# The output weights split in heads 1 to 4 and kept in DRAM; the output product three tiles behind the attention

## The diff under test

w_out is split in heads 1 to 4, two slices of 128 rows in each head: SyncE loads a raw slice in step j = 1 or 4 into columns 1024 to 2047 of the first plane of p_all (unused while tiles are short), ScalarE makes its high part and VectorE its low part at the end of step j = 2 or 5 in the other two planes, and SyncE stores both parts in the new DRAM tensor w_out_parts in step j = 3 or 6. The high parts are loaded back into the ring of u in steps 13 to 15 of head 6 and step 0 of head 7, slice by slice as the projections free it; the low parts in steps 0 and 1 of head 7. No engine splits w_out in head 7 any more. OUT0 is 3: step j of head 7 makes output tile j - 3, and three tiles are left after the attention. The last head's result isn't stored in o_dram: the transposes take their last 128 columns from o_sum in SBUF. The staging places of the MLP's factors move by one tile.

```diff
-OUT0 = 4
+OUT0 = 3
+W_OUT_HEADS = (1, 2, 3, 4)
...
+def split_w_out(h, j, first):
+    return 2 * (h - W_OUT_HEADS[0]) + (j - first) // 3 if h in W_OUT_HEADS and j in (first, first + 3) else None
...
+    w_out_raw = p_all[:, 0, D:2 * D]
+    w_out_split = p_stage[:, 1:3, D:2 * D]
...
     def dve_output(dve, a):
-        if a >= 2:
+        if a >= ALL - NT + 2:
+            dve.wait_ge(o_turned, 2 * ((a - 2) % NT) + 2)
+        elif a >= 2:
             dve.wait_ge(o_stored[par], 16 * (a // 2))
...
     def high_w_out(act, kt):
-        if kt == 0:
-            act.wait_ge(proj_half, 2 * ALL)
-        act.wait_ge(w_out_loaded[kt // HALF], 16 * HALF)
-        act.activation(w_out_hi[:, kt, :], w_out_raw[:, kt, :], ACT.Copy).then_inc(w_out_hi_set, 1)
+        act.wait_ge(w_out_raw_loaded, 16 * (kt + 1))
+        if kt:
+            act.wait_ge(w_out_stored, 32 * kt)
+        act.activation(w_out_split[:, 0, :], w_out_raw, ACT.Copy).then_inc(w_out_hi_set, 1)
...
+    def store_w_out(sp, kt):
+        sp.wait_ge(w_out_lo_set, kt + 1)
+        for part in range(2):
+            sp.dma_start(w_out_parts[part, kt], w_out_split[:, part, :].bitcast(F32)).then_inc(w_out_stored, 16)
+
+    def load_w_out(sp, part, kt):
+        w = (w_out_hi, w_out_lo)[part]
+        sp.dma_start(w[:, kt, :].bitcast(F32), w_out_parts[part, kt]).then_inc(w_out_loaded, 16)
...
# load_o
-        a = ALL - NT + t if t < NT - 2 else ALL - 2 * NT + t
-        cols = slice(0, D if t < NT - 2 else D - HD)
+        a = ALL - 2 * NT + t
+        cols = slice(0, D - HD)
# pe_turn_o
-                if t >= NT - 2 and kt == KT - 1:
+                if kt == KT - 1:
                     pe.wait_ge(o_normed, ALL - NT + t + 1)
                     rows = o_sum[:, t % 2, :]
# pe_product
-                pe.wait_ge(w_out_lo_set, KT)
+                if t == 0:
+                    pe.wait_ge(w_out_loaded, 16 * 2 * KT)
# sync, head 7
-            if a >= 2:
+            if 2 <= a < ALL - NT + 2:
                 store_output(sp, a - 2)
# gpsimd, small_step
-            if h == H - 1 and j <= 3:
-                low_w_out(pool, 2 * j)
-                low_w_out(pool, 2 * j + 1)
# scalar, small_step
-            if h == H - 1 and 1 <= j <= 3:
-                high_w_out(act, 2 * j)
-                high_w_out(act, 2 * j + 1)
+            kt = split_w_out(h, j, 2)
+            if kt is not None:
+                high_w_out(act, kt)
# vector, small_step
+            kt = split_w_out(h, j, 2)
+            if kt is not None:
+                low_w_out(dve, kt)
```

More of the change, by code:

```diff
@@ L193, in stage_places @@
             group = (0, 1, 8, 9, 10)
-        elif t < 7:
+        elif t < 8:
             group = (0, 1, 2, 3)
-        elif t < NT - OUT0:
+        elif t < 12:
             group = (0, 1, 2, 3, 4, 5)
@@ L220, in staged_through @@
     return sum(STAGE[i // 2, o][0] == place for i in range(t + 1) for o in made_with(i))
+def split_w_out(h, j, first):
+    return 2 * (h - W_OUT_HEADS[0]) + (j - first) // 3 if h in W_OUT_HEADS and j in (first, first + 3) else None
 def attention_engines(nc, ctx, x, norm1_g, w_in, q_g, k_g, lambdas, w_out, sub_g, norm2_g, o_dram, u_dram,
-                      h_dram, u_ops, at, banks, mlp):
+                      h_dram, u_ops, w_out_parts, at, banks, mlp):
     def sb(name, shape, dt=F32):
@@ L248, in attention_engines @@
     w_out_lo = at("w_out_lo", [P, KT, D], F32R, 32)
-    w_out_raw = at("w_out_raw", [P, KT, D], F32, 32)
     g2_row = at("g2_row", [P, D], F32, 160)
@@ L356, in attention_engines @@
     o_stored = [sem("o_stored0"), sem("o_stored1")]
-    w_out_loaded = [sem("w_out_loaded0"), sem("w_out_loaded1")]
-    w_out_hi_set, w_out_lo_set = sem("w_out_hi_set"), sem("w_out_lo_set")
+    w_out_raw_loaded, w_out_hi_set, w_out_lo_set = sem("w_out_raw_loaded"), sem("w_out_hi_set"), sem("w_out_lo_set")
+    w_out_stored, w_out_loaded = sem("w_out_stored"), sem("w_out_loaded")
     g2_loaded = sem("g2_loaded")
@@ L598, in act_exp @@
                 act.wait_ge(combined, a)
+            if m == 0 and t == BIG and a // NT in W_OUT_HEADS:
+                act.wait_ge(w_out_stored, 64 * (a // NT - W_OUT_HEADS[0] + 1))
             for tile, plane, place in ((BIG, 0, 8), (BIG, 1, 10), (BIG + 1, 0, 9)):
@@ L721, in load_u, with load_raw_w_out @@
           .then_inc(u_loaded[n % US], 16)
+    def load_raw_w_out(sp, kt):
+        if kt:
+            sp.wait_ge(w_out_lo_set, kt)
+        sp.dma_start(w_out_raw, w_out[kt * P:(kt + 1) * P, :]).then_inc(w_out_raw_loaded, 16)
     def high_w_out(act, kt):
-        if kt == 0:
-            act.wait_ge(proj_half, 2 * ALL)
-        act.wait_ge(w_out_loaded[kt // HALF], 16 * HALF)
-        act.activation(w_out_hi[:, kt, :], w_out_raw[:, kt, :], ACT.Copy).then_inc(w_out_hi_set, 1)
+        act.wait_ge(w_out_raw_loaded, 16 * (kt + 1))
+        if kt:
+            act.wait_ge(w_out_stored, 32 * kt)
+        act.activation(w_out_split[:, 0, :], w_out_raw, ACT.Copy).then_inc(w_out_hi_set, 1)
     def low_w_out(engine, kt):
         engine.wait_ge(w_out_hi_set, kt + 1)
-        engine.tensor_tensor(w_out_lo[:, kt, :], w_out_raw[:, kt, :], w_out_hi[:, kt, :].bitcast(F32),
-                             ALU.subtract).then_inc(w_out_lo_set, 1)
+        engine.tensor_tensor(w_out_split[:, 1, :], w_out_raw, w_out_split[:, 0, :].bitcast(F32), ALU.subtract)\
+            .then_inc(w_out_lo_set, 1)
+    def store_w_out(sp, kt):
[5 more added lines that the diff above has]
+        sp.dma_start(w[:, kt, :].bitcast(F32), w_out_parts[part, kt]).then_inc(w_out_loaded, 16)
     def o_row(t):
@@ L1013, in sync @@
                 load_weights(sp, h + 2, range(4))
+            kt = split_w_out(h, j, 1)
+            if kt is not None:
+                if j == 1:
+                    sp.wait_ge(p_turned, groups_through(a - 2))
+                load_raw_w_out(sp, kt)
+            kt = split_w_out(h, j, 3)
+            if kt is not None:
+                store_w_out(sp, kt)
+            place = a - (ALL - NT - US + 1)
+            if 0 <= place < US:
+                if place == 0:
+                    sp.wait_ge(w_out_stored, 32 * KT)
+                sp.wait_ge(proj_half, 2 * (ALL - US + place + 1))
+                for kt in (2 * place, 2 * place + 1):
+                    load_w_out(sp, 0, kt)
             if h == H - 1 and j < 2:
@@ L1019, in sync @@
                 for kt in range(j * HALF, (j + 1) * HALF):
-                    sp.dma_start(w_out_raw[:, kt, :], w_out[kt * P:(kt + 1) * P, :])\
-                      .then_inc(w_out_loaded[j], 16)
+                    load_w_out(sp, 1, kt)
             t = output_tile(h, j)
@@ L1024, in sync @@
                 store_h(sp, t - 1)
-            if t >= -1:
+            if h == H - 1 and j == 1:
+                load_o(sp, 0)
+                load_x(sp, 0)
+            if t >= 0:
                 load_o(sp, t + 1)
-            if t >= -1:
                 load_x(sp, t + 1)
@@ L1062, in sync @@
         for par in range(2):
-            sp.wait_ge(o_stored[par], 16 * (ALL // 2 - 1))
+            sp.wait_ge(o_stored[par], 16 * (ALL - NT) // 2)
     def gpsimd(pool):
@@ L1198, in first_step @@
                 act_turned_qk(act, n - 1)
-            if n >= ALL:
-                high_w_out(act, 0)
-                high_w_out(act, 1)
         def small_step(a, n, nb):
@@ L1377, in small_step @@
         def small_step(a, n, nb):
-            t = output_tile(*split(a))
+            h, j = split(a)
+            t = output_tile(h, j)
             dve_max(dve, a, 0, 0)
@@ L2185, in build_program @@
     h_dram, o_dram = scratch[0], scratch[1]
+    w_out_parts = nc.dram_tensor("w_out_parts", [2, KT, P, D], F32).ap()
     u_dram = nc.dram_tensor("u_scratch", [NT, P, 2 * D], F32).ap()
@@ L2203, in build_program @@
             [a_lambda_q1, a_lambda_k1, a_lambda_q2, a_lambda_k2], a_w_out[0], a_subln_g, norm2_g, o_dram, u_dram,
-            h_dram, u_ops, at, banks, mlp)
+            h_dram, u_ops, w_out_parts, at, banks, mlp)
         mlp_parts = mlp_engines(nc, ctx, h_dram, mlp_w1[0], mlp_w2[0], out[0], at, banks, mlp, last_tile)
```

## The computation

```python
def diff_attention(h, w_in, q_g, k_g, lq1, lk1, lq2, lk2, sub_g, w_out, lambda_init):
    q, k, v = jnp.split(h @ w_in, 3, axis=-1)
    q, k = rms_norm(q per 64, q_g), rms_norm(k per 64, k_g)
    lam = exp(sum(lq1 * lk1)) - exp(sum(lq2 * lk2)) + lambda_init
    # per block of 128 query rows, keys of this 64-row chunk and all earlier ones
    s = einsum('bqhmd,bshmd->bhmqs', qi, k) * scale      # m: the two maps
    p = softmax(where(mask, s, -inf))
    o = einsum('bhqs,bshe->bqhe', p[:, :, 0] - lam * p[:, :, 1], v)
    o = rms_norm(o, sub_g) * (1.0 - lambda_init)         # per head, 128 wide
    return o.reshape(B, S, 1024) @ w_out

def reference(...):
    h = x + diff_attention(rms_norm(x, norm1_g), ...)
    u = rms_norm(h, norm2_g)
    return h + square(relu(u @ mlp_w1)) @ mlp_w2
```

## The kernel as it stood

| | before |
|---|---|
| median of three runs | 2809.66 us |
| profiled execution, own time | 2807.01 us |
| profiled execution, span | 2805.2 us |
| TensorE busy | 2724.4 us (97%) |
| VectorE busy | 1897.3 us (68%) |
| ScalarE busy | 1500.1 us (53%) |
| GpSimd busy | 1076.3 us (38%) |
| mean granted TensorE clock | 0.993 |

### Its profile

One profiled execution on the slowest core, in us unless ns is written; L12 is line 12 of the kernel. 1 busy time (PEld: TensorE's weight loads), 2 busy tenths in 40 slices (PEclk: granted clock), 3 DMA queues, 4 the chain that ended last, 5 costly groups with the idle time before them and its releaser, 6 DMA issues.

```text
span 2805.2 us, 42849 instructions
## 1 busy us (share of the span) xinstructions
PE 2724.4 (97%) x14784; PEld 2373.0 (85%) x14784; DVE 1897.3 (68%) x2726; ACT 1500.1 (53%) x2987; POOL 1076.3 (38%) x956
## 2 busy tenths in 40 slices
PE   7999999999999999979999999999999999999999
PEld 7998989989898999967887788888888888888887
DVE  6777787777778787775776666555555555666655
ACT  5666666666666666664554444444444444344443
POOL 5633424243433424331000354444343444444443
PEclk9999999999999999989999999999999999999999
DMA  8742424243242423223455996666667976666663
GB/s 263 263 146 84 163 97 152 95 147 116 95 153 85 162 97 128 98 87 140 154 184 182 352 371 239 236 237 254 269 244 280 361 282 234 234 233 238 236 236 131
DMA packets 181808, 544.09 MB, mean 194 GB/s; under 512 B 14736, under 2 KB 88208, under 8 KB 136592
## 3 DMA queue, kind: packets, MB, share of 16 engines
q1 hardware_dynamic: 180016, 541.25, 52.9%
q10 hardware_dynamic: 1632, 0.79, 0.1%
HBM read 470.81 MB, written 71.17 MB: 193 GB/s over the span
## 4 chain that ended last, share of the span: by engine, by line
PE 82%; issue 7%; DVE 5%; ACT 3%; DMA 2%; POOL 1%; SPq 0%; ACTq 0%; POOLq 0%; DVEq 0%
PE banks L2163 21%; PE banks L2139 21%; PE banks L421 17%; PE banks L666 5%; PE banks L563 4%; PE banks L565 4%; PE banks L638 4%; PE banks L825 2%; PE banks L668 2%; PE banks L513 2%; DVE mx L582 1%; ACT p_all L605 1%; DMA u<-u_factors 1%; DVE p_all L627 1%; ACT pt_hi L647 1%
## 5 line engine op out<-in xcount | busy, mean ns | idle before, releaser
L2139 PE MATMUL banks<-u,w 128*128 128x512 f32 x2688 | 614.6, 390 | 3.6 <-issue 2.1
L421 PE MATMUL banks<-w_hi,u_ring 128*128 128x384 f32 x2048 | 590.4, 348 | 12.1 <-DVE u_ring L1315 4.0
L2139 PEld LDWEIGHTS banks<-u,w 128*128 128x128 f32 x2688 | 505.4, 188 | 109.8 <-issue 3.7
L2163 PE MATMUL banks<-w,a_hi 128*128 128x512 f32 x1792 | 551.9, 389 | 1.6 <-issue 1.1
L1905 POOL TENSOR_TENSOR w<-w_raw,w 128x1024 fp32r<-128x1024 f32 x96 | 245.2, 2568 | 553.2 <-ACT w L1954 278.2
L605 ACT ACTIVATE p_all<-banks,bias 128x1024 f32<-128x1024 f32 (+7 forms) x384 | 331.7, 866 | 182.9 <-DVE bias L585 116.3
L2163 PEld LDWEIGHTS banks<-w,a_hi 128*128 128x128 f32 x1792 | 336.3, 188 | 72.1 <-issue 2.4
L421 PEld LDWEIGHTS banks<-w_hi,u_ring 128*128 128x128 f32 x2048 | 376.5, 189 | 17.4 <-issue 11.4
L2163 PE MATMUL banks<-w,a_lo 128*128 128x512 f32 x896 | 348.6, 389 | 0.0
L451 POOL TENSOR_TENSOR qk_rs<-qk_var,minus_half 128x4 f32<-128x4 f32 x128 | 129.5, 1011 | 564.7 <-DVE qk_var L445 564.7
L421 PE MATMUL banks<-w_lo,u_ring 128*128 128x384 f32 x1024 | 344.9, 337 | 0.0
(11 more groups left out here) (151 smaller groups left out, 4730.1 us busy)
## 6 DMA issues: line engine op xcount, KB each, us to landing
u<-u_factors SPq DMA_DIRECT2D x224, 1024.0 KB, 9.4
u_ring<-u_scratch SPq DMA_DIRECT2D x112, 1024.0 KB, 5.2
w_raw<-in_mlp_w SPq DMA_DIRECT2D x128, 512.0 KB, 6.7
u_scratch<-u_ring SPq DMA_DIRECT2D x16, 1024.0 KB, 4.9
u_factors<-q_hi SPq DMA_DIRECT2D x23, 512.0 KB, 4.3
u_factors<-q_lo SPq DMA_DIRECT2D x23, 512.0 KB, 4.4
w_raw<-in_a_w_in SPq DMA_DIRECT2D x90, 128.0 KB, 4.6
p_all<-in_x SPq DMA_DIRECT2D x16, 512.0 KB, 5.7
```

The source lines that it names most:

```text
L421: last = pe.matmul(proj[:, 0:3 * HD], u[:, part, kt, :], w[:, kt, :], start=(kt == 0 and part == 0 and w is w_hi), stop=(kt == KT - 1 and ...
L2139: last = pe.matmul(banks[:, UP_BANKS[p] + f, :], w[:, 2 * k2 + k, f * P:(f + 1) * P], u[:, :, part, k, :], start=(STARTS[p] and k2 == 0 an ...
L2163: last = pe.matmul(banks[:, DOWN_BANKS[p] + t, :], a[:, p % 2, f, t * P:(t + 1) * P], b[:, f, :], start=(STARTS[p] and f == 0 and a is a_h ...
```

## Expected

TensorE was taken to bound the kernel, starved only in steps 0 to 3 of head 7. About 10 us gained there, less 1 us for splits and 0 to 1 us for MLP loads, was netted as 2809.7 - 9.7 = 2800.0 us, range 2793 to 2806.

## Measured

Change in run time: +0.54%.

The changed kernel took 2822.81 us (median of six runs, 2819.32 to 2825.45) against 2807.88 us for the kernel before (six runs): a ratio of 1.0054, 95% interval 1.0042 to 1.0065. It is 15 us slower; the forecast was 9 to 10 us faster.

A forecast was written before the change was run, and what follows sets the result against it.

The forecast's parts named there:

- a gain of about 10 us in head 7: Head 7: about 5 us from steps 1 and 2, about 3.5 us from step 3, another 1 to 2 us from small waits.
- 1 us for splitting w_out in the early heads: Heads 1 to 4: eight splits at ends of short steps cost 1 us in all, as TensorE hardly waits there.
- 0 to 1 us for the start of the MLP: MLP start: loads of first weights and factors start one tile nearer to their use, costing 0 to 1 us.
- the inference that TensorE hardly waits in these heads: Heads 1 to 4: since TensorE hardly waits, splits of about 1 us on ScalarE and 1.3 on VectorE cost 1 us together.
- The strongest contrary way: Heads 1 to 4 splits delay TensorE 1.3 us each, MLP starts late: 2812 us; chance of over 0.2% slower 0.06.
- Steps 1 and 2: Head 7: each shrinks from about 7 us by 2 to 3 us, about 5 us in all, without splits and GpSimd's subtraction.
- The wait of 3.6 us in step 3: Head 7, step 3: the first product now stands in front of the values, so a wait of about 3.5 us goes.

## Review

### Why the prediction was wrong

**What was forecast.** 2800 us, range 2793 to 2806: a gain of about 10 us in head 7, against 1 us for splitting w_out in the early heads and 0 to 1 us for the start of the MLP. The kernel took 2822.81 us against 2807.88 us. The terms of the forecast, 9.5 to 10.5 us less 1 us and less 0 to 1 us, give a gain of 7.5 to 9.5 us; it wrote 9 to 10.

**The main cause: the splits in the early heads cost 18 us, not 1.** The eight splits in heads 1 to 4 (ScalarE makes the high part of a slice of w_out, VectorE the low part, at the end of a short step) lengthened these heads by 18.2 us. With ScalarE's and VectorE's splitting operations left out, and all their transfers kept, that loss was 0.4 us and the kernel took 2803.5 us. The step that failed was the inference that TensorE hardly waits in these heads (12.1 us in 1078), so there must be room for 1 us on ScalarE and 1.3 us on VectorE. That TensorE seldom waits says nothing of how much later the others may be before it does. In a short step VectorE's maximum, ScalarE's exponentials and high part, VectorE's low part, and TensorE's products of them follow one another, and VectorE had no gap between o_sum and the next maximum. The split put 2.64 us in there (1.42 us waiting for ScalarE in the same step, 1.22 us its own), and the step grew by 2.0 us in step 3 and 1.7 us in step 6. The spare room was some 0.6 to 0.9 us, the difference of these numbers. With VectorE's half moved one step later, so that it waited for nothing, the heads lost 9.2 us in the profiled execution (2815.99 us), and the kernel's median was 2811.73 us. The steps with ScalarE's half alone were as long as before. VectorE's half took 1.7 us there in place of 1.22, with GpSimd at work beside it. Of the 18.2 us, 1.6 us are one step of head 2 in which TensorE's granted clock fell.

**The strongest contrary way was named and underpriced.** It stood beside a chance of 0.06 for a slower kernel. It had the splits delay VectorE's maxima "by a full 1.3 us each" and the MLP start late for its data, and ended at 2812 us. The mechanism was the one that happened; the size left out the wait for ScalarE, as the two halves of a split stand in one step, VectorE's behind ScalarE's.

**The gain in head 7 was real and its sum right, partly by luck.** ScalarE's blocks of 2 us in front of the exponentials and GpSimd's subtractions beside VectorE are gone; the stretch from the first step of head 7 to the first up product fell from 344.5 to 333.3 us, 11.2 us, where about 10 was forecast. 8.2 us of it come with moving the split out of head 7 (measured with the product four tiles behind), 3.0 us with the third tile in place of the fourth. The parts were not as forecast. Steps 1 and 2 were to shrink from about 7 us by 2 to 3 us each. Step 1 took 5.1 us before and 4.9 after: TensorE's wait of 3.9 us for the low part of the turned probabilities is still 3.6 us, as ScalarE's exponentials there wait for VectorE's maximum (1.6 us) with the split gone too. Step 2 fell from 7.5 to 4.2 us with the product four tiles behind; with three it takes 7.3 us, as the transposes for the first output tile now stand in it. The wait of 3.6 us in step 3 went as forecast. And the clock, for which the forecast had no term, gave back 1.8 us over the first 24 matmuls of the output product (7.6 us at a granted clock of 0.73 before, 5.8 us at 1.00 after).

**The start of the MLP cost 8.2 us, not 0 to 1.** The forecast saw that weights and factors are asked for nearer to their use and assumed that there was time. There was none: the first weights are asked for only when the last values are done (SyncE waits 11.9 us for this), and this request stands 27.8 us ahead of the first up product in place of 35.3, 7.5 us nearer. From that request to the first down product the traces before, after and with the factor loads requested later move 28.4 MB in 80.3 to 82.2 us at 346 to 354 GB/s. TensorE is busy 6.4 us less in this stretch after the change than before, and the stretch is no shorter. Asking for the factors later took away TensorE's wait of 6.9 us for the last tile's normalisation, and gave it 9.5 us of waits for factors; with 4 MB less to move as well (only a quarter of each row of the last factors stored) the stretch took 72.9 us and the kernel 2812.59 us. So three tiles behind was itself a loss: without the splitting work the kernel took 2803.5 us with three and 2797.5 us with four tiles behind, and with it 2822.81 and 2816.5 us. No run with all of its work was faster than the kernel before. Whether GpSimd, or another step, could take the split without this loss is not shown.

**The sum.** 18.2 - 11.2 + 8.2 = 15.2 us, of 15.7 us between the profiled spans.

### What to carry to other kernels

A share of 97% on one engine does not make the others' work free: before putting an operation into a step, follow the chain through that step and look for the gap in that engine's own timeline where it would stand, and keep its two halves on two engines out of the same step, so that neither waits for the other. When work is moved ahead so that a stage begins earlier, look at what its data wait for: if the transfers already fill the stretch from the request to the first use (here 92 to 95% of the DMA engines' time), an earlier start of the stage can gain nothing, and a removed wait comes back under another name.

### What the runs showed of the hardware

- VectorE is held up by GpSimd. The combination of 128x256 elements, which reads two operands in SBUF, took 2.46 us while GpSimd subtracted 128x1024 elements in 2.35 us, and 0.48 us with GpSimd off that work; it ended 0.3 us after GpSimd's subtraction did. VectorE's subtraction of 128x1024 elements took 1.7 us beside GpSimd's work on the projected rows and 1.22 us without it. The Trainium skill, SBUF — State Buffer, section "SBUF: two separate sides", says that VectorE and GpSimd share a pair of ports, and that a VectorE instruction with two inputs in SBUF and a GpSimd instruction that reads SBUF block each other for the whole instruction; the trace agrees.
- A short wait can be followed by a lower clock. The granted clock of TensorE fell from 2.4 to 1.2 GHz for 3.4 us from 466.2 us on, 1.5 us after the end of TensorE's wait of 1.8 us in step 3 of head 2, and step 4 took 8.9 in place of 7.3 us. Heads 1, 3 and 4, with the same splits, did not show it in that trace; with the factor loads requested later, heads 1 and 3 did.
- Transfers at the MLP's start ran at 346 to 354 GB/s over 80 us. The Trainium skill, DMA: Bandwidth & Descriptors, section "Bandwidth", gives about 358 GB/s for a core when both cores of an HBM domain stream; this kernel runs on one core, and no run here shows that case. That figure is no ceiling here: 16 us of the kernel before moved more (stages as above):

```profile
1584.00:1600.00 16.00, 13.20 (x57) 10.23 (x56) 14.49 (x15) 10.30 (x14) 2.06 (x1) 0.98 0.99 402
```
